# The end of an mLSTM cell: head norm scaled on ScalarE, the last chunk by halves, constant products in the wait

**Profiler page.** One profiled execution on the slowest core, in us unless ns is written; L12 is line 12 of the kernel. 1 busy time (PEld: TensorE's weight loads), 2 busy tenths in 40 slices (PEclk: granted clock), 3 DMA queues, 4 the chain that ended last, 5 costly groups with the idle time before them and its releaser, 6 DMA issues. The chain is left out here.

```text
span 1442.1 us, 16358 instructions
## 1 busy us (share of the span) xinstructions
PE 1346.1 (93%) x6672; PEld 720.6 (50%) x6672; DVE 511.6 (35%) x1046; ACT 300.5 (21%) x516; POOL 39.1 (3%) x64
## 2 busy tenths in 40 slices
PE   8999999999999898988899997899999999889885
PEld 7877873333333333334677886683333333333331
DVE  5365582123212122122634258583122122122121
ACT  5243330011011011011443135440011011010111
POOL 1000000000000000000000000000000000000000
PEclk9999999999999999999999998899999999999998
DMA  9320959999999999998131102859999999999994
GB/s 368 162 88 5 384 212 420 427 427 427 425 427 428 428 426 428 428 428 342 59 117 62 56 1 111 331 205 416 428 426 428 427 427 428 426 426 428 427 427 185
DMA packets 40060, 465.85 MB, mean 323 GB/s; under 512 B 6448, under 2 KB 6576, under 8 KB 12720
## 3 DMA queue, kind: packets, MB, share of 16 engines
q1 hardware_dynamic: 35088, 455.33, 75.3%
q0 software_dynamic: 4608, 8.40, 1.5%
q10 hardware_dynamic: 288, 1.05, 0.2%
HBM read 460.55 MB, written 12.58 MB: 328 GB/s over the span
## 5 line engine op out<-in xcount | busy, mean ns | idle before, releaser
L1159 PE MATMUL bank<-ring,xT 128*64 128x512 f32 x2048 | 461.7, 598 | 43.4 <-DMA ring<-in_w_pack 43.2
L1159 PEld LDWEIGHTS bank<-ring,xT 128*64 128x64 f32 x2048 | 149.2, 137 | 311.4 <-issue 311.1
L1198 PE MATMUL bank<-ring,pad 128*64 128x512 f32 x1024 | 236.0, 602 | 6.5 <-DVE pad L1386 3.2
L1376 DVE COPY xT<-bank 128x512 f32<-128x512 f32 x60 | 41.5, 691 | 442.2 <-PE bank L1145 442.2
L1198 PEld LDWEIGHTS bank<-ring,pad 128*64 128x64 f32 x1024 | 68.6, 137 | 164.0 <-issue 150.9
L1294 ACT ACTIVATE pad<-bank 128x256 f32<-128x256 f32 x64 | 24.5, 383 | 460.3 <-PE bank L1159 460.3
L1300 ACT COPY pad<-bank 128x512 f32<-128x512 f32 x64 | 37.4, 585 | 343.9 <-PE bank L1198 343.9
L1386 DVE COPY pad<-bank 128x256 f32<-128x256 f32 x64 | 27.0, 422 | 177.5 <-PE bank L1173 177.5
L1145 PEld LDWEIGHTS bank<-x_sb 128*128 128x128 f32 x480 | 58.1, 191 | 49.1 <-issue 46.2
L1215 PE MATMUL bank<-pad,x_sb 64*128 64x512 f32 x256 | 72.3, 641 | 1.4 <-ACT pad L1300 1.4
L1145 PE MATMUL bank<-x_sb 128*128 128x128 f32 x480 | 69.5, 288 | 1.6 <-DVE xT L1376 1.6
(11 more groups left out here) (299 smaller groups left out, 1480.7 us busy)
## 6 DMA issues: line engine op xcount, KB each, us to landing
ring<-in_w_pack SPq DMA_DIRECT2D x190, 2048.0 KB, 33.4
ring<-in_mlstm_w_in SPq DMA_DIRECT2D x6, 2048.0 KB, 7.9
ring<-in_w_out SPq DMA_DIRECT2D x2, 4096.0 KB, 12.9
ring<-in_conv_slabs SPq DMA_DIRECT2D x5, 1536.0 KB, 12.2
ring<-in_w_kv_mem SPq DMA_DIRECT2D x2, 2048.0 KB, 27.6
ring<-in_w_pack SPq DMA_DIRECT2D x4, 1024.0 KB, 40.6
x_rows<-x_sb SPq DMA_DIRECT2D x6, 512.0 KB, 2.8
ring<-in_xT SPq DMA_DIRECT2D x4, 512.0 KB, 7.2
```

Source lines behind the costliest of these rows:

```text
L1159: last = nc.tensor.matmul(GU_BANK[e % 2][64 * f:64 * f + 64, :], xgT[e // 2 % 2][:, 4 * h + c, 64 * (e % 2):64 * (e % 2) + 64], gu[:, c, f ...
L1198: last = nc.tensor.matmul(Y_BANK[e % 2][64 * n:64 * n + 64, :], hidT[e % 2][:, c, 64 * f:64 * f + 64], dn[:, f, c, 512 * n:512 * n + 512], ...
L1376: V.tensor_copy(xgT[q % 2][:, 4 * h:4 * h + 4, :], o[:, :].rearrange("p (c r) -> p c r", c=4)).then_inc(xcopied, 1)
```

**Starting point.**

| what | value |
|---|---|
| time, median of 3 | 1439.66 us |
| the profiled execution's own time / its span | 1443.98 us / 1442.1 us |
| TensorE busy | 1346.1 us (93%) |
| VectorE / ScalarE busy | 511.6 us (35%) / 300.5 us (21%) |
| DMA share, GB/s, 980 to 1440 us | 0.97, 410 |
| TensorE busy, 862 to 876 and 876 to 890 us | 14.00 of 14.00 in both |
| VectorE busy in the same stretches | 12.83 and 12.52 of 14.00 |
| TensorE busy, 890 to 906 us | 3.38 of 16.00, granted clock 0.62 |

**Reference program.**

```python
    h = num / jnp.maximum(jnp.abs(den), jnp.exp(-m_t))[..., None]     # per head and token
    ...
    mu = jnp.mean(h, axis=-1, keepdims=True)
    var = jnp.mean(jnp.square(h - mu), axis=-1, keepdims=True)
    h = ((h - mu) * lax.rsqrt(var + LN_EPS)).transpose(0, 2, 1, 3).reshape(nb, seq, MIX_W)
    h = (h * norm_g).astype(x.dtype)
    return jax.nn.sigmoid(o_gate) * h, q_mem
    ...
    y = jnp.concatenate([h_loc, h_mem], axis=-1) @ w_out[i]
    x = layer_norm(ALPHA * x + y, ln1_g[i], ln1_b[i])
    m = grouped_moe(...)                     # 32 experts, their weights streamed from memory
    x = layer_norm(ALPHA * x + m, ln2_g[i], ln2_b[i])
```

**Modification.**

- In chunks 0 to 2 the subtraction of the mean and the scaling move from VectorE (six `tensor_scalar`) to ScalarE (six `activation` with `Identity`, a scale and a bias that VectorE prepares in `set_shift`). On ScalarE they stand before the exponential of the next chunk's weights, on VectorE the multiplication with the gate now stands after `weigh_scores`.
- At the end, chunk 3 is divided before chunk 2 is normed. Chunk 3 is then normed by halves, three heads on each engine, turned by halves into other PSUM banks (2 and 3), and copied out by both engines.
- TensorE gets 40 constant products (128 columns) before the turn of chunk 2 and 14 after the turn of chunk 3.
- In the output projection the first product (high by high) of k = 0 of the four token tiles waits only for the high halves (`hi_ready`).

```diff
 # out_pe (of out_blocks)
+                pe.wait_ge(hi_ready, 1)
+                for t in range(TT):
+                    nc.tensor.matmul(bank[t][:, :], h_half[0][:, 0, t * P:(t + 1) * P], w_half[0][0][:, 0, :], start=True, stop=False)
                 for k in range(KT):
                     pe.wait_ge(lo_ready, k + 1)
                     for t in range(TT):
-                        last = project(bank[t], 0, t, k)
+                        last = project(bank[t], 0, t, k, first=k == 0)
...
 # cell_phase, TensorE
+            turned_into = lambda c: pair(2 if c == N_CHUNKS - 1 else 4, P)
...
                     def turn_out(c):
                         pe.wait_ge(h_ready, c + 1)
-                        pe.wait_ge(added, 2 * min(c + 2, N_CHUNKS))
-                        if c == N_CHUNKS - 1:
-                            pe.wait_ge(h_out, 2 * c)
+                        if c < N_CHUNKS - 1:
+                            pe.wait_ge(added, 2 * min(c + 2, N_CHUNKS))
                         for h in range(ML_HEADS):
-                            last = nc.tensor.transpose(pair(4, P)[h // 3][:, h % 3, :], hh[c % 2][:, h, :], ident[:, :])
+                            if c == N_CHUNKS - 1 and h == 3:
+                                last.then_inc(h_turned, 1)
+                                pe.wait_ge(h_ready, c + 2)
+                            last = nc.tensor.transpose(turned_into(c)[h // 3][:, h % 3, :], hh[c % 2][:, h, :], ident[:, :])
                         last.then_inc(h_turned, 1)
+                    def keep_warm(n):
+                        for _ in range(n):
+                            nc.tensor.matmul(bank[6][:, 0:P], ones_bf[:, :], ones_bf[:, :], start=True, stop=True)
...
                     open_gates(4)
-                    for c in (N_CHUNKS - 2, N_CHUNKS - 1):
-                        turn_out(c)
+                    pe.wait_ge(inter_read, 2 * N_CHUNKS - 2)
+                    keep_warm(40)
+                    turn_out(N_CHUNKS - 2)
+                    turn_out(N_CHUNKS - 1)
+                    keep_warm(14)
 # cell_phase, ScalarE
+                    def normalise(c):
+                        act.wait_ge(shifted, c + 1)
+                        for h in range(3 if c == N_CHUNKS - 1 else 0, ML_HEADS):
+                            last = nc.scalar.activation(hh[c % 2][:, h, :], hh[c % 2][:, h, :], ACT.Identity,
+                                                        bias=shift6[c % 2][:, h:h + 1], scale=std6[c % 2][:, h:h + 1])
+                        last.then_inc(normed6, 1)
...
                     for c in range(N_CHUNKS):
+                        if c:
+                            normalise(c - 1)
                         if c < N_CHUNKS - 1:
                             weights(c + 1)
                         gate(c)
-                        if c:
+                        if 0 < c < N_CHUNKS - 1:
                             write_out(c - 1)
-                        act.wait_ge(var6, c + 1)
-                        nc.scalar.activation(std6[:, :], mv6[:, :, 1], ACT.Sqrt, bias=eps_col[:, :]).then_inc(std_done, 1)
+                        std(c)
+                    normalise(N_CHUNKS - 1)
+                    write_out(N_CHUNKS - 2)
                     write_out(N_CHUNKS - 1)
 # cell_phase, VectorE
+                    def set_shift(c):
+                        dve.wait_ge(std_done, c + 1)
+                        then(V.reciprocal(std6[c % 2][:, :], std6[c % 2][:, :]))
+                        V.scalar_tensor_tensor(shift6[c % 2][:, :], mv6[c % 2][:, :, 0], -1.0, std6[c % 2][:, :],
+                                               ALU.mult, ALU.mult).then_inc(shifted, 1)
                     def norm(c):
-                        dve.wait_ge(std_done, c + 1)
-                        then(V.reciprocal(std6[:, :], std6[:, :]))
-                        for h in range(ML_HEADS):
-                            last = V.tensor_scalar(hh[c % 2][:, h, :], hh[c % 2][:, h, :], mv6[:, h, 0:1], std6[:, h:h + 1], ALU.subtract, ALU.mult)
-                        then(last)
-                        dve.wait_ge(o_out, c + 1)
-                        V.tensor_tensor(...).then_inc(h_ready, 1)
+                        dve.wait_ge(normed6, c + 1)
+                        open_heads(c, 0, ML_HEADS)       # waits for o_out, multiplies with ogate, h_ready
+                    def norm_last():
+                        c = N_CHUNKS - 1
+                        set_shift(c)
+                        ...                              # heads 0 to 2 as before, on VectorE
+                        open_heads(c, 0, 3)
+                        dve.wait_ge(normed6, c + 1)
+                        open_heads(c, 3, ML_HEADS)
+                        dve.wait_ge(h_turned, c + 2)
+                        ...                              # heads 3 to 5 copied out with norm_g
...
                     for c in range(N_CHUNKS):
                         sums_and_state(c)
+                        if c:
+                            set_shift(c - 1)
                         if c < N_CHUNKS - 1:
                             compare(c + 1)
-                        if c:
-                            norm(c - 1)
                         if c < N_CHUNKS - 2:
                             weigh_keys(c + 1)
                         if c < N_CHUNKS - 1:
                             weigh_scores(c + 1)
+                        if 0 < c < N_CHUNKS - 1:
+                            norm(c - 1)
                         divide(c)
-                    norm(N_CHUNKS - 1)
+                    norm(N_CHUNKS - 2)
+                    norm_last()
```

More of the change, by code:

```diff
@@ L699, in out_pe, with project @@
             def out_pe(pe):
-                def project(o, n, t, k):
+                def project(o, n, t, k, first=False):
                     (w_hi, w_lo), (h_hi, h_lo) = ((a[:, k, :] for a in w_half[n]), (a[:, k, t * P:(t + 1) * P] for a in h_half))
                     for i, (a, b) in enumerate(((h_hi, w_hi), (h_lo, w_hi), (h_hi, w_lo))):
+                        if first and i == 0:
+                            continue
                         last = nc.tensor.matmul(o[:, :], a, b, start=(k == 0 and i == 0), stop=(k == KT - 1 and i == 2))
@@ L1692, in mlstm_phase @@
                 den = sb("den", [P, ML_HEADS], at=ph)
-                stat6, mv6 = sb("stat6", [P, ML_HEADS, 6], at=ph), sb("mv6", [P, ML_HEADS, 2], at=ph)
-                std6 = sb("std6", [P, ML_HEADS], at=ph)
+                stat6 = sb("stat6", [P, ML_HEADS, 6], at=ph)
+                mv6 = [sb(f"mv6_{i}", [P, ML_HEADS, 2], at=ph) for i in range(2)]
+                std6 = [sb(f"std6_{i}", [P, ML_HEADS], at=ph) for i in range(2)]
+                shift6 = [sb(f"shift6_{i}", [P, ML_HEADS], at=ph) for i in range(2)]
                 decay = pos_or_none[:, :, :].rearrange("p t e -> p (t e)")[:, 0:ML_HEADS * N_CHUNKS].rearrange(
@@ L1973, in mlstm_phase @@
                 cell_phase(ph, locals_of=dict(qT=qT, kT=kT, v_aug=v_aug, ogate=ogate, row_sel=row_sel, cols=cols, top_row=top_row,
-                                              ex=ex, S=S, kw=kw, qC=qC, state=state, den=den, stat6=stat6, mv6=mv6, std6=std6,
+                                              ex=ex, S=S, kw=kw, qC=qC, state=state, den=den, stat6=stat6, mv6=mv6, std6=std6, shift6=shift6,
                                               decay=decay, hh=hh, split_in_cell=(IN_CELL, raw_weights(None, IN_CELL)[0][0])))
@@ L1981, in cell_phase @@
             ex, S, kw, qC, state, den = (d[n] for n in ("ex", "S", "kw", "qC", "state", "den"))
-            stat6, mv6, std6, decay, hh = (d[n] for n in ("stat6", "mv6", "std6", "decay", "hh"))
+            stat6, mv6, std6, shift6, decay, hh = (d[n] for n in ("stat6", "mv6", "std6", "shift6", "decay", "hh"))
             HD = ML_DH + 1
@@ L1992, in cell_phase @@
             h_ready, h_turned, h_out, inter_read = s("h_ready"), s("h_turned"), s("h_out"), s("inter_read")
-            scored = s("scored")
+            scored, shifted, normed6 = s("scored"), s("shifted"), s("normed6")
+            turned_into = lambda c: pair(2 if c == N_CHUNKS - 1 else 4, P)
             third = lambda w: bank[6][:, 0:3 * w].rearrange("p (h d) -> p h d", h=3)
@@ L2110, in write_out, with std @@
                         act.wait_ge(h_turned, c + 1)
-                        for i in range(2):
+                        for i in range(1 if c == N_CHUNKS - 1 else 2):
                             for j in range(3):
                                 h = 3 * i + j
-                                last = nc.scalar.mul(headsT[:, h, c * P:(c + 1) * P], pair(4, P)[i][:, j, :], norm_g_sb[:, h:h + 1])
+                                last = nc.scalar.mul(headsT[:, h, c * P:(c + 1) * P], turned_into(c)[i][:, j, :], norm_g_sb[:, h:h + 1])
                             last.then_inc(h_out, 1)
+                    def normalise(c):
[4 more added lines that the diff above has]
+                        last.then_inc(normed6, 1)
```

(38 more changed lines are left out.)

**Forecast.** It took the projection to be bound by the cell's tail and w_out's load together. A start 0.2 to 3.1 us later, less 1.4 us from early products, gave -1.2 to +1.7, middle +0.2; forecast 1439.4 us, range 1436.4 to 1442.2.

**After the run.** The edit hardly moved the run time (+0.2%).

The changed kernel takes 1443.14 us (median of 8 runs, 1441.27 to 1445.07), the kernel before 1439.99 us beside it (8 runs). The ratio is 1.002, 95% interval 1.001 to 1.0029: by this ratio it is slower by about 2.9 us (1.4 to 4.2); the two medians lie 3.15 us apart.

What follows compares the result with a forecast made beforehand.

Steps and rivals of the forecast that it cites:

- the end of the cell is worth almost nothing: Cell's tail before the output projection: shortening it by several microseconds brings at most 0.2 to 1.6 us, then w_out is awaited.
- The 0.2 to 1.6 us: Start of the output projection: the most that a shorter tail of the cell can bring before w_out binds.
- The upper end: Start of the output projection: 1.6 us from a shorter tail, with w_out's bytes all moved at about 902.0, projection beginning at 903.63.
- the issue of w_out is what moves: Middle chunks: TensorE's order sets w_out's issue; turns of chunks 0 and 1 each 0.9 to 1.6 us later, issue 1.8 to 3.3.
- The six scalings on ScalarE: Middle chunks: six activations ahead of the exponential, priced at 1.66 us by the six copies; 1.63 us leaves VectorE.
- The table load of 1.28 us: ScalarE in the middle chunks: probably a table load of 1.28 us between the scalings and the exponential.
- The clock: Output projection: the clock still falls because TensorE waits for w_out with nothing to do, as before; no size given.
- the early products give back 1.4 us: Output projection: TensorE starts after two casts instead of at 906.22, about 1.4 us earlier, and stays busy.
- later phases are shifted as a whole: After the output projection: later phases only shift as a whole; no separate size given.
- 1.8 to 3.3 us: Middle chunks: delay of w_out's issue from the later turns of chunks 0 and 1; projection starts 0.2 to 3.1 us later.
- the prediction's middle: Whole kernel: middle of the summed effect, +0.2 us, within -1.2 to +1.7 us.
- faster: Whole kernel: middle chunks lose nothing, early products keep their 1.4 us, 1436.7 us; chance 0.26.

**Why the prediction named the place and missed the size.**

The main cause: the change slows the middle of the cell, not its end, and the load of w_out, on which the output projection waits, is issued 6.0 us later (47.86 instead of 41.82 us after the decay rows of chunk 1). With the scaling of chunks 0 and 1 put back on VectorE and all else kept, the kernel takes 0.9979 of the time before (0.9969 to 0.9988); with only that move (the scaling on ScalarE ahead of the exponential, and with it VectorE's shift and the later multiplication with the gate), 1.0032 (1.0021 to 1.0042). The changed kernel stands between them, 1.002 (1.001 to 1.0029), since the early products of the output projection give some back (alone they bring the kernel to 0.9983 of its time, 0.9974 to 0.9993).

**That the end of the cell is worth almost nothing: right.** The prediction said that the output projection also waits for the 4 MB of w_out, so that a shorter end becomes waiting. The end did become 2.0 us shorter, counted from w_out's issue, and ScalarE's first cast then waited 3.78 us for the DMA. From issue to first cast it took 12.63 us before and 12.61 after. The 0.2 to 1.6 us that the prediction still left for it came out at 0.02. The upper end took w_out as there when its bytes stopped moving (about 11 us after the issue), while in the kernels in which the first cast waited for w_out it started 12.6 to 12.7 us after the issue.

**That the issue of w_out is what moves: right, and mis-sized.** The prediction said that each of the turns of chunks 0 and 1 comes 0.9 to 1.6 us later and w_out's issue 1.8 to 3.3. The traces show 1.8 us for the turn of chunk 0, 2.6 more for that of chunk 1, and 6.0 for the issue, the last 1.65 of it from the clock. In each chunk the exponential and with it the finished heads come 2.5 us later; in chunk 0 TensorE had other work for 0.7 of them. What made it longer than expected:

- The six scalings on ScalarE were priced by the six copies of the turned heads, 1.66 us. They take 2.42. One copy takes 372 ns (median), one scaling 479; the copy has one operand per partition, the scaling two (scale and bias), and reads SBUF instead of PSUM. The Trainium skill, "ScalarE: Activation LUTs", section "What ACT_TABLE_LOAD costs", gives 186 ns plus 0.833 ns a column, and 93 ns for each such operand. For 128 columns, an estimate by that page is 386 and 479 ns; the trace has 372 and 479.
- The table load of 1.28 us, given as probable and so no surprise, is there in both chunks. The scalings themselves need none: they follow the square root directly, and the load stands between them and the exponential. The Trainium skill, on the same page "ScalarE: Activation LUTs", section "Table sets: the hidden batching unit", says that cheap functions such as identity are in every set; the trace agrees.
- The clock. The prediction expected it to fall only in the wait for w_out. But TensorE waits 2.46 us ahead of the turn of chunk 1, and the granted clock behind it is 0.60 on the mean; from that turn to w_out's issue it takes 10.76 us instead of 9.11, so 1.65 us more. With constant products put into the two waits the clock stayed at 1.00 and the issue came 1.64 us sooner; the time went to 1.0006 of before (0.9997 to 1.0015), an interval that overlaps with the changed kernel's, so the gain shows in the trace and not surely in the time.

**That the early products give back 1.4 us: right for layer 1, and layer 0 was left out.** From the first cast to the first product it is 1.19 us instead of 2.59. Alone they make the kernel 2.4 us faster (1.0 to 3.7). From the first cast to the end of the projection's first half the changed kernel needs 24.68 us instead of 26.84; in the kernel with the early products alone it is 25.72. By the granted clock, TensorE runs at half for about 4.6 us behind its first product before, 3.0 in the changed kernel and 5.2 with the early products alone. A microsecond less at half clock is worth about half a microsecond; so the estimate is 0.8 us won by the changed kernel and 0.3 lost by the other beside the 1.4, and the sums are the measured 2.2 and 1.1. The same products also start early in layer 0, on which the prediction was silent: from the first cast of the heads to the end of the first half that projection needs 24.35 us instead of 25.32.

**That later phases are shifted as a whole: right.** From the end of the projection's first half to the end of the span the traces show 511.63 us before and 511.85 after.

**The step that failed** is thus the term "1.8 to 3.3 us" for the delay of w_out's issue, which was 6.0: 1.8 and 2.6 for the two turns, and 1.65 for the half clock behind the second wait, which the sum had put at nothing. Put in its place with the measured give-back, -2.2 us in this stretch, the traces give +3.9 us where the prediction's middle was +0.2 and its upper end +1.7. The 0.97 us of layer 0, which the sum lacked too, bring this to +2.9, and the measured ratio stands for +2.9 (1.4 to 4.2). That the left-out gain made the miss smaller is luck. The prediction gave "faster" twice the chance of "slower", although its own sum of delays held nothing that would have made the middle chunks faster.

What stays open: the differences that the traces show in the two layers add up to a sum inside the measured interval for the changed kernel and three of the four others; for the kernel with the move to ScalarE alone the sum is +6.3 us, where the time shows 3.0 to 6.0. And which of the moved instructions of the middle chunks matters most (the scaling's length, its place ahead of the exponential, or the gate's later multiplication) was not tried by itself. The trace makes the last a serious rival: the heads are scaled at 875.37 us, TensorE waits from 877.04, but their multiplication with the gate stands behind the weighing of the scores and starts only at 878.50.

**What to carry to other kernels.**

Before work is moved to an idle engine, look at what that engine does next: here VectorE was relieved of 1.63 us a chunk, but 2.42 us of scaling and a table load of 1.28 us came to stand ahead of the exponential that VectorE and TensorE wait for. It started 2.5 us later in each chunk; the rest ran beside VectorE's comparison. An engine that works in program order turns such a delay into its own wait, and a wait of 2.5 us on TensorE also cost 1.65 us at half clock. And where two things end together, as the cell's end and the landing of w_out do here, shortening one is worth nothing until the issue of the other comes sooner.

**What the runs showed of the hardware.**

- TensorE's clock fell behind a wait of 2.46 to 2.48 us in two kernels (granted 0.60 and 0.57 in the 4 us behind it, then 1.00 again); a wait of 0.36 us of the weight load in the same place left it at 1.00, and so did 1.34 us ahead of the turn of chunk 0, and 38 constant products in the wait with 0.33 us left over.
- The 14 constant products at the end did not keep the clock up. They ran at 0.50 themselves, behind a turn that had waited 2.72 us; then TensorE had nothing to do for 4.13 us, in which 1.00 was granted for a while (901 to 903 us), and its first products of the projection ran at 0.50 again:

```profile
898.00:900.00 2.00, 1.93 (x17) 1.60 (x15) 0.87 (x3) 1.09 (x5) 0.00 (x0) 0.50 1.10 475
...
902.00:903.00 1.00, 0.00 (x0) 0.00 (x0) 0.00 (x0) 0.13 (x1) 0.00 (x0) 1.00 0.73 246
...
904.00:905.00 1.00, 0.94 (x2) 0.83 (x3) 0.88 (x2) 1.00 (x4) 0.00 (x0) 0.50 1.08 217
```

- A change of ScalarE's table between the scalings and the exponential cost 1.28 us and no more: the load starts 0.02 us after the last scaling ends, and the exponential 0.01 us after the load.
- Of the 4 MB load of w_out the bytes had all moved about 11 us after the issue (kernel before), but ScalarE's cast, where it waited for this load, started 12.6 to 12.7 us after the issue (four kernels).
